# Three of four projections with high and low x side by side in 512-column products, in a hybrid attention and mixture-of-experts layer

### What does this kernel compute?

```python
# x (1, 256, 2048) float32; 16 heads of 64 on both attention branches; 4 groups of 8 experts
proj = jnp.einsum('bsd,dc->bsc', h, w_in[l])
q_a, k_a, v_a, q_b, k_b, v_b = jnp.split(proj, IN_SPLITS, axis=-1)
o_a = stick_breaking_attention(q_a, k_a, v_a)
o_b = sliding_window_sink_attention(q_b, k_b, v_b, rel_bias, sw_sinks[l])
mixed = jnp.concatenate([_rmsnorm(o_a, sb_out_gain[l]), _rmsnorm(o_b, sw_out_gain[l])], axis=-1)
h = _layernorm(DEEPNORM_ALPHA * h + jnp.einsum('bsc,cd->bsd', mixed, w_out[l]), ln1_g[l], ln1_b[l])
# best group of 4, then the two best of its 8 experts; each expert: (silu(x Wg) * (x Wu)) Wd
moe = hierarchical_moe(h, w_router_group[l], ..., w_gate[l], w_up[l], w_down[l])
h = _layernorm(DEEPNORM_ALPHA * h + moe, ln2_g[l], ln2_b[l])
```

### Which lines change?

- The projections of q_b, k_a and v_a multiply the high weights with the low and the high x side by side, one product of 512 columns in place of two of 256, and add the third product to the right half of the bank. VectorE adds the halves with `reduce_sum`, where ScalarE copied the result before; the scaling of q_b moves to k_b. The projection of q_a stays as it was.
- The two router halves are added by one product (128 rows against two stacked unit matrices) in place of two.
- The two best experts are found by counting, for each expert, those that beat it, in place of two rounds of maximum, comparison and first position; the differences for the gates are taken later.
- The first expert group takes gate and up in turn, one piece of each.
- The last 2 MB piece comes as two transfers, with a semaphore each; the rows of gain and shift of the last LayerNorm are spread before the last products; the relative-bias rounding at the start moves from GpSimd to VectorE.

```diff
+            def project_wide(s, u, c, to, done, first=0, end=KD):
+                pe.wait_ge(lo_ready[c], s + 1)
...
+                for k in range(first, end):
+                    mm(to[:, :].rearrange("p (h t) -> p h t", h=2), hi[:, k, :], x_lo_hi[:, k, :, :],
+                       start=(k == 0), stop=(k == KD - 1))
+                    last = mm(to[:, T:2 * T], lo[:, k, :], x_hi[:, k, :], start=False, stop=(k == KD - 1),
+                              skip_group_check=True)
...
-                project(s, u, 1, bank[2], ka_mm)
+                project_wide(s, u, 1, bank[2], ka_mm)
...
-                project(s, u, 3, bank[7], vt_mm)
+                project_wide(s, u, 3, bank[7], vt_mm)
...
-                    project(s + 1, 1 - u, 0, bank[4], qb_mm, 4, KD)
+                    project_wide(s + 1, 1 - u, 0, bank[4], qb_mm, 4, KD)
...
+            def both_halves(s, done, to, b, ready):
+                dve.wait_ge(done, s + 1)
+                dve.reduce_sum(to[:, :], bank[b][:, :].rearrange("p (h t) -> p t h", h=2), AX.X).then_inc(ready, 1)
...
+                both_halves(s, ka_mm, ka_sb, 2, ka_ready)
                 for e in range(2):
                     dve.wait_ge(exp_b, 6 * s + 3 * e + 3)
...
+                both_halves(s, vt_mm, vt_sb, 7, vt_ready)
 
                 def gain(which, raw_ready):
...
+                if not last:
+                    both_halves(s + 1, qb_mm, qb_sb, 4, qb_ready)
                 gain(0, oa_raw)
...
-            for half in range(2):
-                if half == 0:
-                    pe.wait_ge(router_ready, 1)
-                else:
-                    pe.wait_ge(router_low, 1)
...
+            pe.wait_ge(router_ready, 1)
+            pe.wait_ge(router_low, 1)
+            for a in range(TA):
+                last = mm(bank[1 + a][:, P:P + ROUTED], logits_t[:, P * a:P * a + P], stacked, start=True, stop=True)
...
-            for k in range(2):
-                step(dve.reduce_max(e_max[k], e_log, AX.X))
...
+            dve.tensor_tensor(beaten[:, :, :, 0:PER_GROUP], others, own, ALU.is_gt).then_inc(route_step, 1)
+            steps[0] += 1
+            step(dve.tensor_tensor(beaten[:, :, :, PER_GROUP:2 * PER_GROUP], others, own, ALU.is_equal))
+            step(dve.tensor_tensor(beaten[:, :, :, PER_GROUP:2 * PER_GROUP], beaten[:, :, :, PER_GROUP:2 * PER_GROUP],
+                                   lower_e.rearrange("p (a e) c -> p a e c", a=1).to_broadcast(pairs), ALU.mult))
+            step(dve.reduce_sum(e_rank, beaten, AX.X))
+            step(dve.tensor_scalar(either, e_rank, 1.5, None, ALU.is_lt))
...
                 if first:
-                    gate_up(0, (0,))
+                    gate_up_slices(0)
                     gather(0, (2, 3))
-                    gate_up(0, (1,))
+                    gather(1)
+                    for m in (1, 2, 3):
+                        gate_up_slices(m)
...
-            load_group(QUADS - 1, 0)
+            load_group(QUADS - 1, 0, UNITS - 1)
...
+            for h, done in enumerate((arrived, last_half_in)):
+                sp.dma_start(place[:, h, :], w_down[QUADS - 1, 3, :, (2 + h) * CHUNK:(3 + h) * CHUNK]).then_inc(done, 16)
...
+                    last_rows(LAST_ROWS[:3])
                 down(3, 1)
```

More of the change, by code:

```diff
@@ L119, in hybrid_block @@
         with ExitStack() as rounded:
-            _, ring_r, ln_gb_r, xt_arena_r, ot_arena_r, hx_r = arenas(rounded, "_r", f32r)
-        attention, ring, ln_gb, xt_arena, ot_arena, hx = arenas(ctx, "", f32)
+            _, ring_r, x_both, xt_arena_r, ot_arena_r = arenas(rounded, "_r", f32r, (("x_both", [P, 2, KD * T]),))
+        attention, ring, ln_gb, hx, xt_arena, ot_arena = arenas(
+            ctx, "", f32, (("ln_gb", [P, 2, D]), ("hx", [P, TA, D])))
         y_arena = sb("y_arena", [P, TA * D])
@@ L175, in hybrid_block @@
         logits_t = sq_arena[:, 0:T]
+        stacked = kv_arena[:, 640:640 + ROUTED]
+        lower_e = sq_arena[:, 640:640 + PER_GROUP * PER_GROUP].rearrange("p (e c) -> p e c", c=PER_GROUP)
+        beaten = ot_arena[:, 0:4 * PER_GROUP * PER_GROUP].rearrange("p (a e c) -> p a e c", a=TA, e=PER_GROUP)
         oh_f32 = z_arena[:, 0, 0:320]
@@ L182, in hybrid_block @@
         kvb_lo = ot_arena_r[:, :].rearrange("p (k c) -> p k c", c=2 * P)
-        x_hi = hx_r[:, :, :].rearrange("p a (k t) -> p (a k) t", t=T)
-        x_lo = ln_gb_r[:, :, :].rearrange("p a (k t) -> p (a k) t", t=T)
+        x_lo = x_both[:, 0, :].rearrange("p (k t) -> p k t", t=T)
+        x_hi = x_both[:, 1, :].rearrange("p (k t) -> p k t", t=T)
+        x_lo_hi = x_both[:, :, :].rearrange("p h (k t) -> p k h t", t=T)
         sp_hi = xt_arena_r[:, 2560:2560 + 2 * ZW].rearrange("p (e w) -> p e w", e=2)
@@ L247, in hybrid_block @@
         hot = [by_tile(routing(TA * PER_GROUP)) for _ in range(2)]
-        e_max = [routing(TA) for _ in range(2)]
+        e_rank = by_tile(routing(TA * PER_GROUP))
         first_of, e_off, e_exp, total = routing(TA), routing(TA), routing(TA), routing(TA)
@@ L439, in _, with load_duo @@
                     pair_chunks(2 * i + u, u, True)
-            def load_duo(group, g, to, done):
+            def load_duo(group, g, to, done, slices=False):
                 d, v = divmod(g, 2)
                 rows, n = ((w_gate, w_up)[d % 2], d // 2) if g < GATE_UP else (w_down, d - GATE_UP // 2)
+                if slices and g < GATE_UP:
+                    rows, n, v = (w_gate, w_up)[g % 2], g // 4, g // 2 % 2
                 src = rows[ds(group, 1), n, :, 2 * v * CHUNK:2 * (v + 1) * CHUNK]
@@ L453, in early_duo @@
                 place, arrived, _ = first_place(g)
-                load_duo(0, g, place, arrived)
+                load_duo(0, g, place, arrived, True)
             def output_chunk(n):
@@ L498, in _, with load_group @@
                     early_duo(g)
-            def load_group(group, before):
-                for g in range(UNITS):
+            def load_group(group, before, units=UNITS):
+                for g in range(units):
                     sp.wait_ge(duo_used, UNITS * group + before + (g - PLACES + 1))
@@ L539, in _ @@
             pool.memset(sq_acc[:, :, :], 0.0).then_inc(pool_setup, 1)
[L540 to L553, removed]
+            pool.wait_ge(pool_setup, 2)
             pool.wait_ge(bias_ready, 4)
@@ L580, in _ @@
             pool.tensor_tensor(rms, rms, cst[:, C_MH:C_MH + 4], ALU.pow).then_inc(rms_ready, 1)
+            pool.wait_ge(rms_ready, 1)
+            pool.wait_ge(ob_mm, PAIRS)
+            pool.tensor_tensor(stacked, ident[:, 0:ROUTED], ident[:, 64:64 + ROUTED], ALU.add).then_inc(pool_setup, 1)
+            pool.wait_ge(pool_setup, 5)
+            pool.wait_ge(parts_ready, 4)
+            pool.memset(logits_t, 0.0).then_inc(pool_setup, 1)
+            pool.wait_ge(pool_setup, 6)
             pool.wait_ge(ln_step, 3)
@@ L627, in _ @@
                 for half in range(2):
-                    copy(kb_sb[64 * half:64 * half + 64, kv, :],
-                         bank[6][64 * kv:64 * kv + 64, 0:T]).then_inc(kvb_ready, 1)
+                    act.mul(kb_sb[64 * half:64 * half + 64, kv, :],
+                            bank[6][64 * kv:64 * kv + 64, 0:T], HD ** -0.5).then_inc(kvb_ready, 1)
             act.wait_ge(vb_mm, 1)
@@ L716, in pair @@
                 copy(o_raw[:, 0, :], bank[3][:, 0:T]).then_inc(oa_raw, 1)
-            scale_qb(0)
+            act.wait_ge(qb_mm, 1)
             with act.Fori(0, PAIRS // 2 - 1) as i:
@@ L753, in _ @@
             act.wait_ge(router_mm, 1)
+            act.wait_ge(pool_setup, 6)
             copy(logits_t[0:ROUTED, :], bank[0][0:ROUTED, 0:T]).then_inc(router_ready, 1)
@@ L821, in _ @@
             dve.tensor_copy(oh_bf[:, :], oh_f32[0:96, :]).then_inc(rel_ready, 1)
+            dve.wait_ge(rel_in, 16)
+            dve.tensor_copy(rel_hi[:, :], rel3[0:96, :]).then_inc(rel_step, 1)
+            dve.wait_ge(rel_step, 1)
+            dve.tensor_tensor(rel_r, rel3[0:96, :], rel_hi[:, :], ALU.subtract).then_inc(rel_step, 1)
+            dve.wait_ge(rel_step, 2)
+            dve.tensor_copy(rel_mid[:, :], rel_r).then_inc(rel_step, 1)
+            dve.wait_ge(rel_step, 3)
+            dve.tensor_tensor(rel_r, rel_r, rel_mid[:, :], ALU.subtract).then_inc(rel_step, 1)
+            dve.wait_ge(rel_step, 4)
+            dve.tensor_copy(rel_lo[:, :], rel_r).then_inc(rel_step, 1)
+            dve.wait_ge(rel_step, 5)
+            for part, src in enumerate((rel_hi, rel_mid, rel_lo)):
+                rows = slice(part * BUCKETS, (part + 1) * BUCKETS)
+                dve.tensor_copy(rel_parts[rows, :], src[rows, :]).then_inc(rel_ready, 1)
             for q in range(4):
@@ L934, in pair @@
                     low_parts(s + 1, 1 - u, 3)
+            both_halves(0, qb_mm, qb_sb, 4, qb_ready)
             with dve.Fori(0, PAIRS // 2 - 1) as i:
@@ L995, in layernorm_stats @@
                 dve.scalar_tensor_tensor(shift, mean_var[:, :, 0], -1.0, rstd, ALU.mult, ALU.mult).then_inc(ln_stat, 1)
```

(100 more changed lines are left out.)

26 lines of the change are left out of this document (11 added, 15 removed).

### Where does the old version spend its time?

The page is one execution under the profiler, slowest core; times in us unless marked ns, Lnnn a source line. Parts: engine busy times, 40 slices in busy tenths (PEclk is TensorE's granted clock), DMA queues, the critical chain, the costliest instruction groups (busy, mean ns, idle before and its releaser), DMA issues.

```text
span 1272.9 us, 15466 instructions
## 1 busy us (share of the span) xinstructions
PE 996.4 (78%) x6477; PEld 571.1 (45%) x6477; DVE 382.1 (30%) x671; ACT 288.8 (23%) x479; POOL 53.4 (4%) x59
## 2 busy tenths in 40 slices
PE   8999999999999867677558657676775586676675
PEld 8999999978854323133214222331232132232311
DVE  6667776775532400120022002100200120030014
ACT  6767677763231100000000000000000000000012
POOL 2111111110000000000000000000000000000002
PEclk9999999999999878788788888887887888889888
DMA  9433345298769999999999999999999999999995
GB/s 365 188 132 132 132 159 206 78 406 341 290 279 428 430 431 436 429 432 429 429 436 431 432 429 430 437 430 431 430 431 435 434 428 430 436 422 428 428 428 209
DMA packets 29064, 463.00 MB, mean 364 GB/s; under 512 B 3920, under 2 KB 4048, under 8 KB 7392
## 3 DMA queue, kind: packets, MB, share of 16 engines
q1 hardware_dynamic: 28176, 462.33, 86.1%
q10 hardware_dynamic: 848, 0.09, 0.1%
HBM read 460.31 MB, written 2.10 MB: 363 GB/s over the span
## 4 chain that ended last, share of the span: by engine, by line
DMA 59%; PE 37%; DVE 2%; ACT 1%; issue 1%; SPq 0%; ACTq 0%; POOL 0%; DVEq 0%
DMA store<-in_w_exp_up 31%; DMA store<-in_w_exp_down 16%; PE bank L1496 8%; DMA ring<-in_w_exp_up 6%; PE bank L1249 5%; PE bank L1250 4%; PE bank L1251 4%; PE bank L1506 4%; DMA ring<-in_w_exp_down 3%; PE bank L1276 2%; PE bank L1278 2%; PE bank L1277 2%; DMA small<-in_b_router_expert 1%; PE bank L1467 1%; DMA ring<-in_w_in 1%; PE bank L1318 1%
## 5 line engine op out<-in xcount | busy, mean ns | idle before, releaser
L1496 PE MATMUL bank<-store,ot_arena 128*32 128x512 f32 x1536 | 226.1, 742 | 133.1 <-DMA store<-in_w_exp_up 122.8
L1496 PEld LDWEIGHTS bank<-store,ot_arena 128*32 128x32 f32 x1536 | 53.7, 132 | 287.0 <-DMA store<-in_w_exp_up 144.7
L1506 PE MATMUL bank<-store,xt_arena 128*32 128x512 f32 x768 | 121.7, 792 | 74.0 <-DMA store<-in_w_exp_down 74.0
L1249 PE MATMUL bank<-hx_r,ring_r 128*128 128x256 f32 x512 | 148.8, 291 | 0.0
L1119 DVE TENSOR_SCALAR ot_arena<-bank,small 128x128 f32<-128x128 f32 x64 | 26.2, 410 | 405.2 <-PE bank L1467 405.2
L1250 PE MATMUL bank<-ln_gb_r,ring_r 128*128 128x256 f32 x512 | 144.9, 283 | 0.0
L1251 PE MATMUL bank<-hx_r,ring_r 128*128 128x256 f32 x512 | 144.9, 283 | 0.0
L1467 PEld LDWEIGHTS bank<-kv_arena,hx 128*128 128x128 f32 x512 | 114.8, 311 | 26.3 <-issue 25.4
L1467 PE MATMUL bank<-kv_arena,hx 128*128 128x128 f32 x512 | 119.1, 387 | 0.5 <-DVE kv_arena L1070 0.5
L1506 PEld LDWEIGHTS bank<-store,xt_arena 128*32 128x32 f32 x768 | 29.9, 139 | 159.8 <-issue 78.9
L597 ACT ACTIVATE ring_r<-ring 128x2048 fp32r<-128x2048 f32 x48 | 91.7, 1910 | 39.2 <-DMA ring<-in_w_out 37.4
(11 more groups left out here) (239 smaller groups left out, 950.2 us busy)
## 6 DMA issues: line engine op xcount, KB each, us to landing
store<-in_w_exp_gate SPq DMA_DIRECT2D x24, 4096.0 KB, 33.3
store<-in_w_exp_up SPq DMA_DIRECT2D x24, 4096.0 KB, 33.4
store<-in_w_exp_down SPq DMA_DIRECT2D x24, 4096.0 KB, 33.8
ring<-in_w_in SPq DMA_DIRECT2D x32, 1024.0 KB, 7.5
ring<-in_w_exp_gate SPq DMA_DIRECT2D x12, 2048.0 KB, 22.4
ring<-in_w_exp_down SPq DMA_DIRECT2D x12, 2048.0 KB, 30.3
ring<-in_w_exp_up SPq DMA_DIRECT2D x10, 2048.0 KB, 33.6
ring<-in_w_out SPq DMA_DIRECT2D x16, 1024.0 KB, 5.9
```

The source lines that it names most:

```text
L1249: mm(to[:, 0:T], hi[:, k, :], x_hi[:, k, :], start=(k == 0), stop=False)
L1496: last = mm(to, xg[:, k, cols], half_of(w, kk % 2)[:, DE * u:DE * u + DE], start=(k == 0), stop=(k == KD - 1))
L1506: last = mm(to, hid_t[:, j, cols], half_of(w, j % 2)[:, 512 * u:512 * u + 512], start=(j == 0), stop=(j == FT - 1))
```

### How fast was the old version?

| what | value |
|---|---|
| median of 3 runs | 1273.12 us (1272.9 to 1274.57) |
| the profiled execution's own time, and its span | 1274.85 us, 1272.9 us |
| busy over the span: PE, PEld, DVE, ACT, POOL | 996.4, 571.1, 382.1, 288.8, 53.4 us |
| moved by DMA | 463.00 MB, mean 364 GB/s |
| chain that ended last, by engine | DMA 59%, PE 37%, DVE 2%, ACT 1% |
| first gather of the first expert group starts at | 364.19 us |
| first expert products: 16 from | 366.27 us, 3.19 us long in the chain |
| last 16 expert products (the last 2 MB piece): start, length in the chain | 1254.41 us, 1.97 us |
| last DVE instruction of the output ends at | 1268.94 us |

### Faster or slower?

About level: a run takes 0.38% less time than it did.

The change makes the kernel faster: 1269.14 us median of 5 runs (1268.02 to 1271.11) against 1273.12 us (1272.47 to 1275.4). The ratio is 0.9962, with a 95% interval of 0.9951 to 0.9973, that is 3.4 to 6.2 us less, a gain of some 0.4%. The profiled execution has a span of 1267.6 us, 5.3 us under that of before.

The account below looks back on a forecast made before the run. TensorE was taken to bound the pair loop and the full DMA the kernel from about 380 us to the last weights. Terms -5.2 + 0.9 - 1.7 + 0.6 - 1.4 = -6.8 us gave 1266.3 us, range 1263.5 to 1269.5.

Parts of the forecast that it names:

- Wide products: Pair loop's projections: 384 wide products each save about 14 ns of gap, 5.2 us of TensorE, all on the path.
- VectorE has room for the 24 sums: Pair loop: 24 sums of 512 elements, about 0.7 us each, fit VectorE's idle time; closest wait has 1.55 us of slack.
- The rival: Pair loop: serial VectorE makes TensorE wait 1.5 us per pair, 12 us in all, time 1278 us; chance of slower 0.03.
- Last pair of heads: Last pair, where TensorE already waits on the stick-breaking weights' chain: 0.7 us charged for the sums.
- First pair: First pair of heads, which waits for small transfers: gives back 0.2 us less.
- Router: Serial router: one of two 0.65 us passes goes, ranking falls from 2.6 to about 1.5 us; 1.7 us saved.
- DMA idle: First expert group: new order releases two pieces early and the third later; 0.6 us of DMA idle charged.
- The end: Kernel end: half of the last 1.97 us of products runs under the transfer, rows ready earlier; 1.4 us saved.

### Why was the prediction right on the outcome and wrong on its largest term?

Main cause: the 512-column products. With them alone undone the kernel took 1273.15 us, 0.9994 of the time before (0.9985 to 1.0003), where the whole change took 1269.14 us, 0.9962 (0.9951 to 0.9973). They work as forecast in kind: TensorE is busy 40 of 40 us in the pair loop, and what it saves there moves the start of the full DMA stream and with it the end. By the traces 2.06 us of it are shorter pairs (201.46 to 199.40 us from the first logits of the first pair to those of the last) and 0.91 us are a last pair at full clock, which was not forecast; 0.67 us are given back in the output projection. The forecast of 1266.3 us was 2.8 us too low, inside its range. Where the 5.3 us between the two profiled spans lie, from the traces:

| stretch, us | before | after | wide products undone | after - before |
|---|---|---|---|---|
| start to the first logits | 36.67 | 36.11 | 36.08 | -0.56 |
| to the sums of squares behind the last pair | 228.09 | 225.13 | 228.24 | -2.96 |
| output projection | 83.05 | 83.72 | 83.15 | +0.67 |
| transposes, to the router products | 8.69 | 8.91 | 8.90 | +0.22 |
| to the first expert products | 9.77 | 8.95 | 8.96 | -0.82 |
| to the first refill of a weight piece | 3.27 | 1.99 | 1.99 | -1.28 |
| to the end | 903.36 | 902.79 | 903.18 | -0.57 |

Point by point:

- **Wide products, -5.2 us forecast** (384 products of 512 columns, 14 ns saved by each). This is the term that was mis-sized. It took the pace of 512-column products from a stretch where only such products follow each other, 226 ns. In turn with 256-column ones the two take 353 ns and not 346, so a pair of heads fell by 0.285 us in place of 0.65, 2.3 us over the 8 pairs. Two runs narrow down why: with low and high x as one run in memory the pace stayed at 353 ns; with the wide products in a row and the narrow ones behind them it fell to 347 ns and a pair of heads to 28.23 us. It is taking the two kinds in turn that costs, and not the break in the columns; whether by the widths or by adding to the half of the bank just written stays open. By the Trainium skill ("TensorE: Matmul & The Clock Gate", section "Back-to-back issue gap"), isolated products start N / 2.4 + 2.5 ns apart at full clock, 215.8 and 109.2 ns; an estimate by that page is 2.5 ns saved per wide product, 1.0 us in all. The traces show 226 and 120 ns, and about 13 ns saved where products of one kind follow each other; the measurement decides.
- **VectorE has room for the 24 sums.** Right: a sum takes 0.69 us, forecast at 0.7, and the slack of the closest wait went from 1.55 to 1.48 us. The rival, waits of TensorE in every pair, did not come.
- **Last pair of heads, +0.7 us forecast** (there TensorE waits on a chain that the sums lengthen). Missed, in the other direction: it took 0.91 us less (from its probability transposes on, 19.94 to 19.03 us). The wait grew by 0.06 us only (1.66 to 1.72 us). Before, TensorE's clock fell to half during it, and products of 512 columns started 0.43 us apart from 257.16 to 259.30 us. After, the clock stays full. In all six traces with wide products, one of each kernel, it is full; in the two without them it is half, and with the wide products undone the last pair took 20.15 us. What about them keeps it up was not tried.
- **First pair, +0.2 us forecast** (it waits for small transfers and gains less). It can't be seen: the first logits start anywhere from 34.91 to 36.76 us in kernels with the same start.
- **Router, -1.7 us forecast** (one pass and the ranking rounds fewer, moving the end one for one). The choice is made 1.85 us sooner, but only 0.6 us arrive at the first expert products (-0.82 and +0.22). The step that failed is that a shorter chain moves what stands behind it: 0.2 us go ahead of the router products, which now wait for both halves, 0.3 us behind idle products (whose results nobody uses) that are not done when the choice is, and 0.9 us where TensorE next waits for a count that VectorE gives behind the arithmetic of the gates (TensorE stands 0.95 us, and from the gathers to the first expert products are 2.94 us, before 2.08); part of that arithmetic the change itself moved behind the choice. With that count moved ahead of the arithmetic the wait was gone and the first refill came 0.76 us sooner; with the old router put back it came only 0.52 us later.
- **First expert products, not forecast.** 16 of them took 3.19 us before, at half clock, and take their 1.8 us now: 1.28 us up to the first refill. Before, the clock fell at about 365.4 us, during the gathers (the products that pick the tokens of an expert) and ahead of these products, so that their new order is not the reason. The old router and the shorter idle product behind the rank products (256 columns, which the change had made 512), each put back alone, left the clock full, and so did the wide products undone. Before, TensorE waited 0.57 us ahead of the rank products (which count the tokens of each expert) and 0.51 us ahead of the gathers; with the old router alone only the first of these waits is there, with the shorter idle product alone only the second (0.40 us). The two together were not put back, and what kept the clock stays open.
- **Output projection, not forecast.** 0.67 us are given back: TensorE waits 0.7 us for low parts whose output weights came late. Their load is the longest piece of DMA in the chain there, before and after:

```profile
292.90 11.98 DMA ring<-in_w_out
```

```profile
289.38 12.61 DMA ring<-in_w_out
```

It is released 28.14 us behind the sums of squares in both and takes 0.63 us more after; with the wide products undone it takes 12.08 us, and the stretch 83.15 us, as before. Why the load takes longer was not tried.
- **DMA idle, +0.6 us forecast** (for the order in which the first expert group releases its pieces). From the first refill to the end of the same load of the second group 105.35 us before and 105.49 after: 0.1 us.
- **The end, -1.4 us forecast** (half of the last products under the transfer, and the rows of gain and shift ready earlier). About 0.6 us came, all of it behind the last products: from their start to the end were 18.5 us before, and 17.7 to 18.1 us in the seven kernels with the new end. Splitting the last 2 MB piece gained nothing: its products start 4.83 us behind those of the piece before, where they started 4.85 us behind, since TensorE now reaches them late. The timeline of the kernel after:

```profile
1246.79 1.98 PE L1619 MATMUL bank<-xt_arena,kv_arena 128*128 128x512 f32 x4
...
1248.70 1.13 PE L1659 MATMUL bank<-xt_arena,cst 1*128 1x512 f32 x6
...
1249.77 1.92 PE L1563 MATMUL bank<-ring,xt_arena 128*32 128x512 f32 x16
```

The DMA moves 16 GB/s from 1249.0 to 1249.5 us and nothing behind that, while the products of the last piece stand behind the sums back (L1619), as before, and the rows of gain (L1659, 1.07 us), which the change put ahead of them, until 1249.77 us. They still take 1.92 us.

The forecast of -6.8 us and the measured -4.0 (-3.4 to -6.2) are near each other by luck in part: 2.2 us of half clock, which were not forecast, and 1.4 us of charges that did not come (last pair, first pair, DMA idle) make up for most of the 5 us by which the terms of the wide products, the router and the end were too large. The timed runs put more of the gain on the wide products (4.0 us between the two medians) than the traces do (2.5 of 4.2 us up to the first refill). By its interval the ratio with the wide products undone allows the rest up to 1.9 us, so noise of about 1 us a run does not settle its share.

### What carries over to other kernels?

Take the pace of a product from a stretch with the same neighbours: here products of one width in a row ran faster than two widths in turn, and when widths must mix, all of one and then all of the other is worth trying. When a serial chain on one engine is cut, look at what that engine does next and who waits for it, since a count given late in its program can take back most of the cut. On a stage whose transfers run without a gap to the end, what comes before the first released buffer moves the end, and of the rest only what is left behind the last transfer.

### What was not expected of the hardware?

- A 512-column and a 256-column product in turn take 353 ns, where 12 and 12 of them in two rows take 227.5 + 119 = 347 ns; 512 columns as one run in memory or as two of 256 make no difference (353 ns both ways).
- TensorE ran 512-column products 0.43 us apart at the lower clock level, 1.2 GHz, behind a wait of 1.7 us, and 0.23 us apart at 2.4 GHz behind a wait of 1.72 us in the changed kernel. The Trainium skill ("TensorE: Matmul & The Clock Gate", section "Back-to-back issue gap") has N / 1.2 = 426.7 ns for the lower level, and the trace agrees with 428 ns.
